# Delta rule: subtracting only the column halves that a doubling level can change

**Profile.** The page is one execution under the profiler, slowest core; times in us unless marked ns, Lnnn a source line. Parts: engine busy times, 40 slices in busy tenths (PEclk is TensorE's granted clock), DMA queues, the critical chain, the costliest instruction groups (busy, mean ns, idle before and its releaser), DMA issues. The chain is left out here.

```text
span 4146.3 us, 57771 instructions
## 1 busy us (share of the span) xinstructions
PE 3789.7 (91%) x21519; PEld 3432.8 (83%) x21519; DVE 3049.9 (74%) x5615; ACT 1599.6 (39%) x2924; POOL 1639.4 (40%) x1132
## 2 busy tenths in 40 slices
PE   5988887798999999979999867999999999799996
PEld 3988886698788888879999656987888888799996
DVE  3758784467887878758888824678878787588887
ACT  2330002122466656523333231224666565233332
POOL 1002120130444444467787301304444444688772
PEclk7999997899999999999999988999999999899998
DMA  6200002323899999989999702238999999999995
GB/s 243 67 26 21 1 1 92 112 91 119 297 311 324 324 335 313 324 314 382 384 378 368 303 34 71 87 117 302 312 323 324 335 313 324 315 378 378 388 377 196
DMA packets 586321, 1006.08 MB, mean 243 GB/s; under 512 B 307776, under 2 KB 374592, under 8 KB 581696
## 3 DMA queue, kind: packets, MB, share of 16 engines
q1 hardware_dynamic: 430400, 532.50, 39.0%
q0 software_dynamic: 118784, 402.85, 26.8%
q10 hardware_dynamic: 36864, 67.13, 4.5%
HBM read 876.48 MB, written 125.83 MB: 242 GB/s over the span
## 5 line engine op out<-in xcount | busy, mean ns | idle before, releaser
L793 PE MATMUL p0ups<-hi,p0uwhi 128*128 128x512 f32 x1024 | 409.5, 400 | 3.8 <-DVE p0uwlo L914 2.9
L793 PE MATMUL p1ups<-hi,p1uwhi 128*128 128x512 f32 x1024 | 408.5, 399 | 2.8 <-DVE p1uwlo L914 2.8
L793 PE MATMUL p0ups<-lo,p0uwhi 128*128 128x512 f32 x1024 | 401.0, 392 | 0.0
L793 PE MATMUL p0ups<-hi,p0uwlo 128*128 128x512 f32 x1024 | 400.1, 391 | 0.0
L793 PE MATMUL p1ups<-lo,p1uwhi 128*128 128x512 f32 x1024 | 400.1, 391 | 0.0
L793 PE MATMUL p1ups<-hi,p1uwlo 128*128 128x512 f32 x1024 | 399.8, 390 | 0.0
L1224 PE MATMUL p0vps<-p0vwhi,p0vvhi 128*128 128x384 f32 x1024 | 344.1, 336 | 21.4 <-DVE p0vwlo L1195 21.4
L1224 PE MATMUL p1vps<-p1vwhi,p1vvhi 128*128 128x384 f32 x1024 | 344.3, 336 | 21.1 <-DVE p1vwlo L1195 21.1
L1224 PE MATMUL p1vps<-p1vwlo,p1vvhi 128*128 128x384 f32 x1024 | 343.9, 336 | 0.0
L1224 PE MATMUL p1vps<-p1vwhi,p1vvlo 128*128 128x384 f32 x1024 | 343.7, 336 | 0.0
L1224 PE MATMUL p0vps<-p0vwlo,p0vvhi 128*128 128x384 f32 x1024 | 343.6, 336 | 0.0
(11 more groups left out here) (488 smaller groups left out, 10835.2 us busy)
## 6 DMA issues: line engine op xcount, KB each, us to landing
p0uraw<-in_u SPq DMA_DIRECT2D x128, 512.0 KB, 6.1
p0vraw<-in_vrows SPq DMA_DIRECT2D x128, 512.0 KB, 6.0
p1uraw<-in_u SPq DMA_DIRECT2D x128, 512.0 KB, 6.0
p1vraw<-in_vrows SPq DMA_DIRECT2D x128, 512.0 KB, 6.4
slab<-in_ada_w SPq DMA_DIRECT2D x24, 2048.0 KB, 8.2
a_scratch<-p0ua_out ACTq DMA_DIRECT2D x128, 256.0 KB
a_scratch<-p1ua_out ACTq DMA_DIRECT2D x128, 256.0 KB
g_scratch<-p0ug SPq DMA_DIRECT2D x64, 384.0 KB, 9.8
```

The costliest lines, as they stand in the source:

```text
L793: mm = nc.tensor.matmul(psums[b % 2][:], x[:, b % 3, c * P:(c + 1) * P], y[:, c, S_CTX:T], start=c == 0 and n == 0, stop=c == NC - 1 and n ...
```

**Old kernel.**

- time, median of 3 runs: 4149.93 us (4147.3 to 4150.11)
- profiled execution, time and span: 4148.07 us, 4146.3 us
- TensorE busy over the span: 3789.7 us (91%)
- VectorE busy over the span: 3049.9 us (74%)
- delta stage, 326 to 645 us: TensorE, VectorE busy: 277 us, 258 us
- granted TensorE clock there: 0.94 to 0.97 of full speed

**Task.**

```python
a_mat = jnp.where(strict, bt[..., :, None] * decay * kk, 0.0) + jnp.eye(CHUNK, dtype=F32)
rhs = jnp.concatenate([kb * (bt * jnp.exp(gam))[..., None], vb * bt[..., None]], axis=-1)
sol = lax.linalg.triangular_solve(a_mat, rhs, left_side=True, lower=True, unit_diagonal=True)
w_blk, u_blk = sol[..., :dk], sol[..., dk:]
...
def step(state, xs):
    w_c, u_c, p_c, q_c, k_c, g_c = xs
    u = u_c - jnp.einsum('bhcd,bhde->bhce', w_c, state)
    o = jnp.einsum('bhcd,bhde->bhce', q_c, state) + jnp.einsum('bhti,bhie->bhte', p_c, u)
    state = g_c[..., None, None] * state + jnp.einsum('bhcd,bhce->bhde', k_c, u)
    return state, o
```

**Change tried.** The columns of a tile are taken as pairs of blocks of 2^level columns, by a view of four free dimensions (head, pair, even or odd block, column in the block). X is subtracted from in the odd blocks for direction 0 and in the even ones for direction 1, Z the other way round; the other blocks are left as they are. Each subtraction then has 256 elements a partition where it had 512, in runs of 1, 2, 4, 8, 16, 32 and 64 columns at levels 0 to 6. The number and order of the instructions and all waits stay.

```diff
                         dve.wait_ge(xz_mm, 2 * a + dr + 1)
                         dve.wait_ge(xz, xz_count(n, level, dr))
-                        v.tensor_tensor(X[:, hs, :], X[:, hs, :], bbc[:, hs, :], ALU.subtract).then_inc(xz, 1 if level < LEVELS - 1 else 2)
+                        side = lambda x, odd: x[:, hs, :].rearrange("p h (b e s) -> p h b e s", e=2, s=1 << level)[:, :, :, odd, :]
+                        v.tensor_tensor(side(X, 1 - dr), side(X, 1 - dr), side(bbc, 1 - dr), ALU.subtract).then_inc(
+                            xz, 1 if level < LEVELS - 1 else 2)
                         if level < LEVELS - 1:
-                            v.tensor_tensor(Z[:, hs, :], Z[:, hs, :], kk[:, hs, :], ALU.subtract).then_inc(xz, 1)
+                            v.tensor_tensor(side(Z, dr), side(Z, dr), side(kk, dr), ALU.subtract).then_inc(xz, 1)
                         if dr == 0:
                             tap(1)
```

**After the run.** Change in run time: -0.74%.

With the change the kernel takes 4121.24 us (median of 4 runs, 4111.77 to 4126.27), against 4150.02 us before (median of 4); the ratio is 0.9926, 95% interval 0.9905 to 0.9947: about 29 us faster, between 22 and 39. The profiled execution has a span of 4121.1 us. The gain arises in the delta stage: the mixer stage's sums of squares, which follow it, start at 631.6 us instead of 664.5. Of these 32.9 us, 1.1 were there before the first changed instruction ran (the first subtraction from X starts at 331.42 us instead of 332.54), so the stage itself gave 31.8.

The account below looks back on a forecast made before the run. The prediction took TensorE's waits for VectorE's second-direction subtractions at each level's end as the bound. From 4150.02 us it took 17 us for 25 levels and 2 us for the five last levels: 4131 us, range 4125 to 4139.

Parts of the forecast that it names:

- Halving the elements takes an op from 680 to about 410 ns: VectorE's 130 subtractions in the delta stage: 256 elements take about 410 ns, 270 ns less each, 35 us in all.
- Only the second direction's subtractions count in full; the first's are cut off by TensorE's products after about 0.25 us: Within a level: shorter direction 0 subtractions let direction 1's X start some 0.25 us earlier, until it meets TensorE's products.
- 25 levels at 0.68 us, 17 us: Levels 1 to 5 in the delta stage: next products start 0.7 us earlier a level, 17 us in all.
- Level 0 gains nothing: Level 0's single-element runs on SBUF and PSUM, unpriced by any row: at twice the price an element, nothing counted.
- with level 0 gaining too: Alternative sum for the delta stage if level 0 also gained: 22 to 23 us instead of 19 us.
- The five last levels, X alone, 2 us: Last level of each unit, where only X's subtraction gets shorter: 2 us in all.
- The rival that counted strided operands at three times the price an element: Every level: each subtraction 0.95 us, 0.54 us added to some 33 levels, 4168 us; a slower kernel had chance 0.02.

**Why the prediction was right in its mechanism and too small in its sum.**

The forecast was 4131 us, 19 us less than before, with 4125 as the lower bound of its range; 4121.24 us were measured. **The main cause of the gain is that TensorE had waited for the last two subtractions of each level, those of the second direction. Each became 0.27 us shorter, and they start 0.22 us earlier: at levels 1 to 4 the period fell from 6.33 to 5.58 us, and TensorE's recorded wait for Z from 23.1 us to 0.3.** The forecast was too small because terms beside this one were put too low, level 0 above all. The interval of the measured gain, 22 to 39 us, is wide; that the single terms were too low is read from the traces.

- *Halving the elements takes an op from 680 to about 410 ns.* Right: 408 to 423 ns for all 70 subtractions of X, 406 to 416 for the 60 of Z. The Trainium skill, "VectorE: DVE Perf Modes", in the section on the errata of SBUF-source ops, gives the float32 tensor_tensor add as (N + 151) / 0.96 ns, checked there at N of 512 and 2048. Worked out for N = 256 that is an estimate of 424 ns; the trace is within 4% of it.
- *Only the second direction's subtractions count in full; the first's are cut off by TensorE's products after about 0.25 us.* Right. With direction 1 alone halved a level took 5.80 us, 0.53 less than before; with direction 0 alone 6.11 us, 0.22 less, for the same work saved. The two add up to the 0.75 of both, and a count of VectorE's busy time alone would have given the two the same.
- *25 levels at 0.68 us, 17 us.* Slightly low: 0.75 us, 18.6 us.
- *Level 0 gains nothing, since its runs of one element were counted at twice the price an element.* This is the step that failed, and the largest term that was missed. Its subtractions took 0.41 to 0.42 us like all others, and the five level 0 gained 5.65 us (34.01 to 28.36). With whole columns put back at level 0 alone, the five took 32.85 us and the way from the first unit's first X to the last unit's last level 5.7 us more than with the change (a unit is one forward and one backward token tile; there are five, 0 to 4). The prediction had said that with level 0 gaining too it would be 22 to 23 us, which is still short of 29: the terms below were too low as well. The Trainium skill, "Vector Engine (DVE) Microarchitecture Reference", Measured stream behaviour on trn2, allows the full rate only in runs of two or more adjacent words; here a step of two float32 words, with both sources (one in PSUM) and the output stepping alike, showed no cost, and the measurement decides.
- *Why level 0 gained more than 0.75 us a time.* Five times 0.75 us is 3.7 of the 5.65; the rest comes from the tap, the step of the convolution that VectorE does between the two directions. In units 1 to 4 the way from the first X to the second took 2.51 to 2.66 us there, 2.01 at other levels: beside GpSimd's products the tap took 1.39 to 1.53 us instead of 0.90, and it was on VectorE's path. With the short subtractions that way takes 1.79 to 1.91 us in these units, since part of the tap falls into the wait for TensorE, and since the taps themselves took only 1.18 to 1.31. That last part isn't shown to belong to the change: with whole columns put back at level 0, two of these units had a tap of 1.47 to 1.48 us and took 6.91 us, and two had one of 0.89 to 0.90 and took 6.33.
- *The five last levels, X alone, 2 us.* Too low: with whole columns put back there alone, the way from the last level's X to the next unit's first X took 29.00 to 29.15 us in three of four cases, against 28.34 to 28.44 with the change, about 0.7 us each. Between the kernels before and after, the ways without a long low-clock stretch differ by 0.76 us (29.15 to some 28.39), an estimated 3.8 us for five.
- *Not in the sum: the low clock.* Before each unit's first level TensorE stands idle for some 3.9 us, and then runs for a while at 1.2 instead of 2.4 GHz: in unit 1 of the kernel before its matmul records issue 0.21 us apart there, and 0.11 later. Two of the four ways between units before had a longer such stretch (0.57 and 0.65 of full speed over the 8 us ahead of the first X, otherwise 0.79) and took 0.9 and 1.1 us more. In the changed kernel's trace none of the four had one. The way from the last unit's last X of the first direction to the next stage was 2.5 us shorter (23.2 to 20.7), of which the X accounts for 0.76; the mean clock over 24 us from there was 0.84 instead of 0.80, and with the same short X but a clock of 0.79, in the run with whole columns back at level 0 alone, the way took 22.7 us. Together these are some 3.7 us.

From the first X to the next stage the sum is 18.6 + 5.65 + 3.8 + 3.7 = 31.8 us, the difference of the two traces there (332.0 to 300.2 us); the terms are read from these same traces, so that they add up shows only that none is left out. The whole run gained 29 us by its median. Later stages that the change doesn't touch differ by more than these 3 us between executions: the first layer's last expert phase lasted 544.7 us in the trace before and 549.1 us in the one after, and 544.6 to 551.3 us in the four kernels with part of the change. One trace of each kernel doesn't tell whether the shorter low-clock stretches come with the change or by chance: with direction 1 alone halved two of four units had the long one, with direction 0 alone none.

The rival that counted strided operands at three times the price an element, for 4168 us, is refuted: a subtraction took 0.41 to 0.42 us where that rival had 0.95.

**What to carry to other kernels.**

In a hand-over between two engines, find which of the shortened ops stands last before the other engine's wait: the same saving on VectorE was worth 0.53 us a level there and 0.22 us one step earlier. Where a form of access has no price in the trace, let the range span both prices instead of counting the dear one as the likeliest case; here that and small terms left out made most of the difference between 19 and 29 us, and up to 3.7 us of it, the low clock, may be chance. An op that gets shorter also makes room for what runs long beside it, so a level with a disturbed neighbour can gain more than the others.

**What was not expected of the hardware.**

- VectorE reads and writes float32 at a step of two words, from SBUF and PSUM, at the pace of longer runs: 256 elements in 0.41 to 0.42 us at level 0 as in the runs of 2 to 64 elements of levels 1 to 6.
- A tap with two SBUF sources took 0.89 to 0.90 us as a rule, and while GpSimd worked anything from that to 1.93 us (0.99 to 1.93 in the kernel before), when X's subtraction, with one source in PSUM, kept its 0.67 to 0.69 us. The Trainium skill, "SBUF — State Buffer", SBUF: two separate sides, names a port pair that a VectorE op with two SBUF inputs and a GpSimd op that reads SBUF hold in turn, the one that starts first for its whole length; the trace agrees, in that a GpSimd product of 1.03 us took 1.63 beside a tap.
- After the same idle gap of 3.9 us TensorE's low clock held longer in some units than in others: the mean over the 8 us ahead of the first X was 0.57 to 0.65 in some and 0.79 in the others, and the former took about 1 us more in the kernel before.
